# Order of the prompt attention steps: far and near query blocks in alternation instead of falling block

## The edit

The list of steps is built in another order. Before, the blocks fall: 7,7,7,7,6,6,6,6, and so on to 0,0,0,0. After, each head pair of block 7 is followed by the same head pair of block 0 (7,0,7,0,7,0,7,0), then 6 with 1, 5 with 2, 4 with 3. The number of steps and the work of each step are the same; the sample work keeps its round numbers.

```diff
-STEPS = [(b, i) for b in reversed(range(NB)) for i in range(N_HEADS // 2)]
+STEPS = [(b, i) for far in range(NB // 2) for i in range(N_HEADS // 2) for b in (NB - 1 - far, far)]
```

## What the kernel has to compute

```python
SEQ, N_HEADS, HEAD_DIM, Q_BLOCK, TOPK_MAX = 1024, 8, 64, 128, 256

def select_keys(scores, q_pos, n_keys, k_top):
    k_pos = jnp.arange(n_keys)
    causal = k_pos[None, None, :] <= q_pos[None, :, None]
    _, idx = lax.top_k(jnp.where(causal, scores, NEG_BIG), k_top)
    valid = idx <= q_pos[None, :, None]
    return idx, valid

def sparse_attend(q, kg, vg, valid):
    logits = jnp.einsum('bqhd,bqkhd->bqhk', q, kg).astype(jnp.float32) * HEAD_DIM ** -0.5
    logits = jnp.where(valid[:, :, None, :], logits, -jnp.inf)
    p = jax.nn.softmax(logits, axis=-1)
    return jnp.einsum('bqhk,bqkhd->bqhd', p.astype(vg.dtype), vg)
```

## Baseline

| | us |
|---|---|
| median of 3 runs | 2669.84 (2659.36 to 2670.52) |
| profiled execution, its time | 2667.43 |
| its span in the trace | 2665.6 |
| TensorE matmul busy | 2503.0 (94%) |
| VectorE busy | 1239.3 (46%) |
| ScalarE busy | 612.7 (23%) |
| GpSimd busy | 818.9 (31%) |

### Its profile

How to read it: one execution, slowest core, us unless ns; L and a number is a source line. 1 busy time by engine, 2 the same in 40 slices (tenths; PEclk the granted TensorE clock), 3 DMA queues, 4 the chain that set the end, 5 groups by cost and what they waited for, 6 DMA issues and landing times.

```text
span 2665.6 us, 40241 instructions
## 1 busy us (share of the span) xinstructions
PE 2503.0 (94%) x16075; PEld 2361.0 (89%) x16075; DVE 1239.3 (46%) x2892; ACT 612.7 (23%) x1081; POOL 818.9 (31%) x487
## 2 busy tenths in 40 slices
PE   7999999999999998999889459999999999999997
PEld 6999999999997798999655347899999999999996
DVE  4122222222244889999855695345522222222226
ACT  6211111111024332223254314213311111111102
POOL 2322222222234113999200000324632222222210
PEclk9999999999998899999899668999999999999999
DMA  4211111111013124453322220612021111111101
GB/s 128 64 48 48 48 48 48 48 48 48 17 44 104 56 80 143 151 188 129 136 84 107 66 34 3 230 56 80 29 67 48 48 48 48 48 48 48 32 1 64
DMA packets 183654, 187.55 MB, mean 70 GB/s; under 512 B 18613, under 2 KB 164265, under 8 KB 180890
## 3 DMA queue, kind: packets, MB, share of 16 engines
q1 hardware_dynamic: 159242, 130.79, 16.3%
q0 software_dynamic: 2944, 35.65, 3.6%
q10 hardware_dynamic: 21312, 18.80, 2.1%
HBM read 158.00 MB, written 25.78 MB: 69 GB/s over the span
## 4 chain that ended last, share of the span: by engine, by line
PE 75%; DVE 9%; POOL 7%; issue 4%; ACT 3%; DMA 2%; SPq 0%; ACTq 0%; DVEq 0%; POOLq 0%
PE ps L308 37%; PE ps L330 18%; PE ps L723 5%; PE ps L2047 3%; PE ps L2061 2%; POOL in_weights_split L698 2%; PE ps L1052 1%; POOL past_k_index L1264 1%; PE ps L811 1%; PE ps L1040 1%; POOL past_k_index L1257 1%; PE ps L1775 1%; DVE x_T L1792 1%; POOL x_T L1257 1%; PE ps L78 1%
## 5 line engine op out<-in xcount | busy, mean ns | idle before, releaser
L308 PE MATMUL ps<-normed_split,f_weights_split 128*128 128x344 f32 x6336 | 1005.5, 320 | 1.0 <-DVE normed_split L2208 1.0
L308 PEld LDWEIGHTS ps<-normed_split,f_weights_split 128*128 128x128 f32 x6336 | 999.0, 188 | 1.5 <-issue 1.2
L330 PE MATMUL ps<-f_hidden_split,f_down_split 128*128 128x344 f32 x3168 | 517.5, 322 | 1.5 <-DVE x_T L382 1.5
L330 PEld LDWEIGHTS ps<-f_hidden_split,f_down_split 128*128 128x128 f32 x3168 | 500.7, 188 | 10.5 <-DVE x_T L382 3.1
L368 DVE TENSOR_TENSOR scaled<-squares,ps 128x344 f32<-128x344 f32 x132 | 67.7, 513 | 839.0 <-PE ps L308 836.6
L723 PE MATMUL ps<-normed_split,in_weights_split 128*128 128x344 f32 (+1 forms) x2520 | 412.4, 325 | 22.1 <-POOL in_weights_split L698 19.0
L723 PEld LDWEIGHTS ps<-normed_split,in_weights_split 128*128 128x128 f32 (+1 forms) x2520 | 402.1, 189 | 29.2 <-POOL in_weights_split L698 22.1
L268 POOL TENSOR_TENSOR f_hidden_split<-scaled,f_hidden_split 128x344 fp32r<-128x344 f32 x132 | 122.9, 931 | 970.1 <-DVE f_hidden_split L371 970.1
L382 DVE SCALAR_TENSOR_TENSOR x_T<-ps,x_T 128x344 f32<-128x344 f32 x528 | 272.5, 516 | 221.1 <-PE ps L330 220.9
L219 ACT ACTIVATE squares<-ps 128x344 f32<-128x344 f32 x132 | 60.2, 458 | 1076.5 <-PE ps L308 1076.4
L261 POOL TENSOR_TENSOR f_weights_split<-f_weights_raw,f_weights_split 128x1024 fp32r<-128x1024 f32 x86 | 204.6, 2401 | 45.2 <-ACT f_weights_split L211 45.2
(11 more groups left out here) (317 smaller groups left out, 2242.1 us busy)
## 6 DMA issues: line engine op xcount, KB each, us to landing
f_down_raw<-in_w_down SPq DMA_DIRECT2D x44, 512.0 KB, 3.7
f_weights_raw<-in_w_gate SPq DMA_DIRECT2D x43, 512.0 KB, 3.9
f_weights_raw<-in_w_up SPq DMA_DIRECT2D x43, 512.0 KB, 4.1
in_weights_raw<-in_w_in SPq DMA_DIRECT2D x34, 512.0 KB, 4.0
gates_T<-projected ACTq DMA_DIRECT2D x16, 516.0 KB, 3.9
gates<-gates_T SPq DMA_DIRECT2D x16, 516.0 KB, 4.6
x_meanwhile<-x_T SPq DMA_DIRECT2D x1, 4128.0 KB, 12.1
x_T<-x_meanwhile SPq DMA_DIRECT2D x1, 4128.0 KB, 18.7
```

What stands on the lines that cost most here:

```text
L308: mm = nc.tensor.matmul(m.ps[:, NCH * half + j % NCH, :CH], m.wh[:, 2 * (f % 2) + half, a, k * P:(k + 1) * P], m.xn[:, k, b, cols(c)], sta ...
L330: mm = nc.tensor.matmul(m.ps[:, 6 + n % 2, :CH], m.dh[:, slot, a, o * P:(o + 1) * P], m.hh[:, slot, b, cols(c)], start=(e == 0 and t == 0) ...
```

## Expected

It took wide blocks as bound by TensorE or the chain bias, exponential, normalise, and narrow ones by latency alone; 14 + 4 - 5 - 2 = 11 us off the path gave 2659 us, 8 times in 10 between 2645 and 2673.

## On the chip

Change in run time: +0.40%.

| | before | after |
|---|---|---|
| median, us | 2666.76 (13 runs) | 2677.36 (13 runs) |
| ratio | | 1.0040, 95% interval 1.0028 to 1.0052 |
| span of the profiled execution, us | 2665.6 | 2672.3 |
| attention stage in that trace, us | 181.7 | 190.6 |

The stage is read from one trace of each kernel. It is counted here from the start of VectorE's first `bias` to the end of its last `low`, the last operation of a step, which takes the output's rounded part from the output in PSUM (1311.85 to 1493.58 us before, 1307.30 to 1497.90 us after). It grew by 8.9 us. In the trace of after it begins 4.5 us earlier, ahead of any changed instruction, so the two spans differ by less; the medians differ by 10.6 us.

The account below looks back on a forecast made before the run.

Parts of the forecast that it names:

- its other side: Pairs of wide and narrow blocks: gaps of 2 to 3 us lower TensorE's clock, 16 us lost, about 2675 us; slower 0.08.
- Narrow steps in the shadow of wide ones, 14 us: Last eight steps, blocks 1 and 0: need about 9 us of TensorE, take 22.8; running under wide steps returns up to 14 us.
- The samples' values in the waits, 4 us: Narrow blocks' rounds: samples' values, 1.83 us and more each, fill TensorE's wait for the wide block's exponential; 4 us gained.
- The serial turning of the wide step, 5 us lost: Pairs of 7 and 0: one PSUM place makes turning, copy, turning, next wide logits serial; 1.2 us a pair, 5 us lost.
- The wait ahead of the first values stays: Before the samples' first values: TensorE's 5.47 us standstill remains, since the samples' softmax keeps its rounds.
- The pipeline's drain, 2 us: End of the attention stage: the pipeline drains with block 3 instead of block 0, costing another 2 us.

## Review

### Why the prediction was wrong

The forecast was 2659 us, 11 us under the median known then (2669.84 us). Measured were 2677.36 us, 10.6 us over the median of before in 13 runs each (2666.76 us), ratio 1.0040 (1.0028 to 1.0052).

**Main cause of the outcome.** In the pairs of blocks 7 and 0 TensorE's granted clock fell to 0.64 to 0.76, where the steps of block 7 had 0.88 before. Block 7's logits, which stand on the path there, took 3.4 to 3.8 us where they take 1.92 at the full clock, and its second turning 1.94 instead of 1.04. With idle products (work that nothing reads) put into TensorE's waits in these pairs the granted clock was 1.00 in three of four, and the two blocks took 54.3 us instead of 61.4: 7.1 us of the 12.4 us by which these blocks had grown (the pipeline's end counted apart), in a stage that had grown by 8.9 us because the inner blocks gained 5.0. With only these pairs alternating, all the loss was there (stage 11.0 us longer, ratio 1.0043), while alternating only the inner blocks lost nothing (stage 3.7 us shorter, ratio 0.9990, interval 0.9978 to 1.0002). In agreement, without any idle product but with these pairs moved to rounds in which the samples' values give TensorE 2.8 us more to do, and which the samples' softmax doesn't share, a pair took 10.6 to 10.9 us at a clock of 1.00 instead of 13 to 14 us.

Not all of the 7.1 us is new. The kernel before had two of block 7's logits (2.90 and 3.57 us) and one turning (1.76 us) wholly or partly at the lower level. Against 1.92 and 1.04 us that is 3.4 us. The three logits (3.38, 3.77 and 3.52 us) and four turnings (1.94 to 1.98 us) of the changed kernel give 8.6 us by the same count. So what the change added through the clock is about 5 us, an estimate from these durations.

**What TensorE did before the clock fell.** In the changed kernel it stood idle for up to 2.6 us at a time in a pair of 7 and 0, and worked 8.7 to 10.2 us of 13 to 14 us. In the pairs of 6 with 1, where the values stand in the waits, it worked 39.84 of 42.10 us and kept 1.00. "TensorE: Matmul & The Clock Gate" of the Trainium skill, section "What's actually happening", says that the gate follows how busy TensorE has been recently, that low is the resting state and that there are only two levels. The traces of these pairs agree: block 7's logits took 1.92 us or about twice that, and added activity brought the full clock back. One stretch stands apart: around `columns`, the sum over heads of the samples, made of 64 products with a single column each, TensorE has no gap in the profile (18.50 of 18.50 us), and the granted clock was 0.72 all the same. Busy time in the profile doesn't by itself tell the clock.

**The prediction named this as its other side.** It said that gaps of 2 to 3 us inside a wide and narrow pair could let the clock fall, with 16 us lost and 2675 us as the time; it gave 0.08 to slower by over 0.5%, and 0.56 to the band within 0.5% in which the measured 0.4% lies. The mechanism was right, but that 2675 came within 2.4 us of the median is luck. The clock took 7.1 us and not 16, and without it the stage would still have been about 2 us longer than before (183.8 us with the idle products, against 181.7) and not 11 us shorter. The evidence was in the trace before: in the falling tail, where TensorE worked 18.92 of 25.00 us, the clock was 0.77, and after the 5.5 us wait for the first values the logits of block 6 took 3.3 us. The wrong step here was to treat the clock as a rare accident, with a chance of 0.08.

**Narrow steps in the shadow of wide ones, 14 us: the step that failed.** The prediction took what the last eight steps need of TensorE (9 us) from what they take (22.8 us) and called the rest recoverable. For block 0 nothing of it came back: its steps and those of block 7 took 49.0 us in falling order, and 54.3 us in alternation even with the idle products (both with the wait for the first values). For the inner blocks, block 1 among them, 5.0 us came back in all, together with what the samples' values gave. The narrow steps are paced by a ring through TensorE, ScalarE and VectorE (turn, copy, the next step's exponentials, `low`, normalise), which passes once through every step because ScalarE takes the next exponentials only behind the copy. In the changed kernel's pairs of 4 and 3 the same ring is on the path, 4.3 and 4.0 us a step with the clock at 1.00. This is read from the two traces; no kernel was run with ScalarE's order changed, so that the ring is the reason, and that another order on ScalarE would hide the narrow steps, is not shown.

**The samples' values in the waits, 4 us: a gain of this kind was there.** Four values, 11 us of TensorE, left the rounds of 4 and 3, which got 9.3 us shorter, and entered those of 6 and 1, which got 4.4 us longer. The inner blocks gained 5.0 us by this and by the narrow steps' shadow together; with only the inner blocks alternating the stage gained 3.7 us. The two terms can't be told apart here.

**The serial turning of the wide step, 5 us lost: the direction was right, and the size fits.** With the idle products blocks 7 and 0 took 54.3 us against 49.0 before, 5.3 us in all that the raised clock didn't take back. That the serial path alone makes them isn't shown: in one of these pairs 2.9 us of the samples' softmax on VectorE stood in the chain, and the samples' small loads at the start did in another. The clock works through this path: with the next wide logits issued between the two turnings, and no idle product, blocks 7 and 0 fell from 61.4 to 53.7 us even though the clock stayed at 0.70 in two pairs. Idle products and early logits in one kernel gave 53.8 us, no less than the early logits alone. That fits a loss of 7 us that needs both, wide logits that stand behind the second turning and a low clock under them; but part of the gain from the early logits came with a higher clock in the other two pairs (1.00 and 0.91), and in the kernel with both the clock was still 0.76 in one pair, so the split isn't exact. In the other pairs the early logits only delayed the next copy, and the kernel as a whole went to 1.0060.

**The wait ahead of the first values stays: right.** It was 5.47 us before and 5.53 us after. **The pipeline's drain, 2 us: about right**; from the last step's `bias` to the end it took 8.4 us against 5.5, of which 1.6 us are more than the wider step itself.

### What to carry to other kernels

Before counting latency of narrow steps as recoverable, follow the ring through all engines for one step, in their program order. If it passes once through every step, its sum changes little with the order, and where it is the longest path reordering has little to hide it behind; here that is read from the chains and from pairs that gained nothing, not tested on the ring itself. When a reordering thins out TensorE's work in a stretch, price its path at both clock levels, and look at what the granted clock already is in stretches of the kernel with as much waiting.

Work at fixed rounds (here the samples' values) decides which steps have their waits filled. A reordering moves it against the steps: those it leaves get shorter by nearly all of it (9.3 of 11 us here), where it goes it can cost less than half (4.4 us).

### What the runs showed of the hardware that was not expected

```profile
1454.00:1458.60 4.60, 4.60 (x43) 4.60 (x43) 1.28 (x5) 1.25 (x6) 0.00 (x0) 1.00 0.01 2
1458.60:1468.80 10.20, 10.20 (x48) 7.46 (x47) 2.88 (x13) 2.34 (x7) 0.00 (x0) 0.50 0.01 2
```
